# Plain fp32 products in place of split ones, on a ring of ten weight chunks, in a hybrid attention and convolution layer

## What was changed

- Every product but those of keys and values is plain fp32: `raw` weights by fp32 x, one matmul a step, no cast, no subtraction, no adding of halves. GLU starts from x times the norm's weight and gets the row factor (`rsn`) after the product.
- The ring has 10 chunks instead of 5. Keys and values (12 chunks) keep the split; `wlo` is written over `raw`.
- Tokens are stored by residue mod 4 (token 4m + r at `[r, m]`), so that the tokens of a strided block lie side by side.
- GpSimd gives up its taps and its subtractions; all 248 taps are on VectorE, and a schedule by unit (`taps_in`) places them.
- Prompt attention keeps the values still (64 columns) and streams the probabilities, already divided by their sum, so no transpose of the output. Samples' scores go to row groups of 32, and their sum over nine sets is made in four column groups.
- 22 matmuls on zeros run ahead of the first product. The cache copies move behind the last key chunks.

```diff
-NRAW, NW = 5, 4
+NRAW, NW = 10, 3
-XCOLS = [(C_GLU, TOK), (652, C_GLU), (436, 652), (218, 436), (0, 218)]
+XM = [(M_OWN, MS), (168, 224), (112, 168), (56, 112), (0, 56)]
...
-        def products2(u, steps, chunks):
-            n = width(u)
-            for x, c in enumerate(chunks):
-                part = steps[KT * x:KT * x + KT]
-                pe.wait_ge(s_hi, c + 1)
...
-                    T.matmul(bank(u, 2 * n), wh, xx, start=x == 0 and i == 0, stop=False)
-                lo_ready(pe, c)
-                for i, (_, wl, _, xh) in enumerate(part):
-                    mm = T.matmul(bank(u, n), wl, xh, start=False, stop=x == len(chunks) - 1 and i == len(part) - 1)
+        def plain(u):
+            kind, i, chunks = UNITS[u]
+            nk = {"down": FT, "att": 2}.get(kind, KT)
+            for k in range(nk):
+                n = chunks[k // KT]
+                if k % KT == 0 and u:
+                    landed(pe, n)
...
+                x = {"ub": xw, "ua": xw, "q": xn, "gb": xn, "ga": xn, "co": cx, "att": ox, "out": ht, "fg": nx, "fu": nx, "down": ax}[kind]
+                o = k * 512 + i % 4 * P if kind == "att" else k % KT * P
+                mm = T.matmul(bank(u), raw[n % NRAW][:, o:o + P], x[:, k, :], start=k == 0, stop=k == nk - 1)
...
-                    c0, st = VBLOCKS[g][b]
-                    tok, m = slice(c0, c0 + st * (P - 1) + 1, st), P
...
-                    T.matmul(out, xhi[:, k, tok], whi[c][:, f], start=k == 0, stop=False)
-                    T.matmul(out, xhi[:, k, tok], wlo[c][:, f], start=False, stop=False)
-                    mm = T.matmul(out, xlo[:, k, tok], whi[c][:, f], start=False, stop=k == KT - 1)
+                r, m0 = VBLOCKS[g][b]
+                th, tl = xhi[:, :, r, m0:m0 + P], xlo[:, :, r, m0:m0 + P]
...
+                T.matmul(out, th[:, k], hi, start=k == 0, stop=False)
+                T.matmul(out, th[:, k], lo, start=False, stop=False)
+                mm = T.matmul(out, tl[:, k], hi, start=False, stop=k == KT - 1)
...
             elif kind == "fg":
-                if i >= 2:
-
-                    dve.wait_ge(s_act, i - 1)
-                else:
+                if i == 0:
                     dve.wait_ge(s_nrs, 1)
-                add_halves(u, sil[i % 2][:, :])
-                dve.drain()
-                V.tensor_tensor(sil[i % 2][:, :], sil[i % 2][:, :], rs2[:, :], ALU.mult).then_inc(s_zf, 1)
+                dve.wait_ge(s_unit, u + 1)
+                V.tensor_tensor(sil[i % 2][:, :], bank(u), rs2[:, :], ALU.mult).then_inc(s_fd, 1)
+                dve.drain().then_inc(s_zf, 1)
...
+def taps_in(s):
+    for to, n in ((KT, 0), (12, 3), (U_Q, 1), (U_K0, 1), (U_V0, 3), (U_GB, 5), (U_K1, 1), (U_V1, 7), (U_K2, 8), (U_V2, 10)):
+        if s < to:
+            return n
+    return 8
...
-                T.matmul(o, w[0], vblock(0)[:, f], start=True, stop=False, skip_group_check=True)
+                    mm = T.matmul(ps[rows, 7, c0:c0 + n], vblock(v)[:, f], pt[:, h * NPB + b, q0:q0 + n], start=start, stop=stop, skip_group_check=True)
```

More of the change, by code:

```diff
@@ L45 @@
 NGLU = TOK - C_GLU
-XCOLS = [(C_GLU, TOK), (652, C_GLU), (436, 652), (218, 436), (0, 218)]
[L47 to L61, removed]
+NR = 4
+MS = TOK // NR
+MP = MS + 1
+M_OWN = C_OWN // NR
+MO = OWN // NR
+XM = [(M_OWN, MS), (168, 224), (112, 168), (56, 112), (0, 56)]
+XW = 56 * NR
+NX = len(XM)
+KF = (M_OWN - 32, M_OWN - 128, 0)
+KL = [MP - f for f in KF]
+KPIECES = [[(192, MP)], [(178, MP), (96, 178)], [(172, MP), (86, 172), (0, 86)]]
+VBLOCKS = [["before", "own"], [(r, M_OWN - 128) for r in range(NR)] + ["own"], [(r, P * h) for r in range(NR) for h in range(2)]]
+V_ORDER = [[0, 1], [0, 1, 2, 3, 4], [1, 3, 5, 7, 0, 2, 4, 6]]
 VB0 = (0, 2, 7)
@@ L80 @@
 NCHUNK = DOWN0 + 3 * KT
-NRAW, NW = 5, 4
[L82 to L87, removed]
+NRAW, NW = 10, 3
+KV_CHUNKS = [KV0[g] + i for g in range(NG) for i in range(4)]
 UNITS = []
@@ L116, with first @@
 NBANK = 4
-BY_ACT = ("v",)
+BY_ACT = ("v", "gb", "ga")
 LAST_UNIT = [max(u for u in range(NU) if n in UNITS[u][2]) for n in range(NCHUNK)]
[L121 to L126, removed]
+AT_UNIT = {(kind, i): u for u, (kind, i, _) in enumerate(UNITS)}
 NORMS = [u for u in range(NU) if UNITS[u][0] in "qk"]
-FIRST = {k: next(u for u in range(NU) if UNITS[u][0] == k) for k in ("q", "k", "v", "gb", "ga", "co", "att", "out", "fg", "down")}
+def first(kind):
+    return next(u for u in range(NU) if UNITS[u][0] == kind)
@@ L299, in build @@
+    s_h, s_nsq, s_nx, s_nmean, s_nrs, s_zf, s_sil, s_act = (
+        sem(n) for n in ("s_h", "s_nsq", "s_nx", "s_nmean", "s_nrs", "s_zf", "s_sil", "s_act"))
     s_cache, s_out = sem("s_cache"), sem("s_out")
@@ L337, in width, with bank, xmean_at, by_residue @@
         if kind == "k":
-            c0, c1 = KPIECES[i[0]][i[2]]
-            return c1 - c0
+            m0, m1 = KPIECES[i[0]][i[2]]
+            return NR * (m1 - m0)
         return GW if kind == "v" else OS
+    def bank(u, n=None):
+        return ps[:, u % NBANK, 0:width(u) if n is None else n]
+    def xmean_at(i):
+        w = NGLU if i == 0 else XW
+        return ps[:, 6 + i % 2, 0:w]
+    def by_residue(x):
+        return x.rearrange("p (r m) -> p r m", r=NR)
+    def before(x):
+        return x[:, :, :].rearrange("p k (r m) -> p k r m", r=NR)[:, :, :, M_OWN - 32 - XM[1][0]:]
     def over_tiles(x, n=OS):
@@ L511, in head_mean @@
             T.matmul(ps[:, 4 + q % 2, 0:w], headmean[:, :], sq[q % 2][:, 0:w], start=True, stop=True).then_inc(s_ksum, 1)
-        def products(out, steps, chunks):
-            for i, (wh, _, xh, xl) in enumerate(steps):
-                T.matmul(out, wh, xh, start=i == 0, stop=False)
-                T.matmul(out, wh, xl, start=False, stop=False)
-            for n in chunks:
-                lo_ready(pe, n)
-            for i, (_, wl, xh, _) in enumerate(steps):
-                mm = T.matmul(out, wl, xh, start=False, stop=i == len(steps) - 1)
-            return mm
@@ L609, in ln_mean, with values @@
-        def ln_mean():
-            pe.wait_ge(s_conv, 1)
-            pe.wait_ge(s_convp, 1)
-            for k in range(KT):
-                mm = T.matmul(ps[:, 7, 0:OS], allmean[:, :], conv[:, k, :], start=k == 0, stop=k == KT - 1)
-            mm.then_inc(s_lmean, 1)
+        def values(u):
+            kind, (g, b), chunks = UNITS[u]
+            kv = [KV_CHUNKS.index(c) for c in chunks]
+            m = P if b < len(VBLOCKS[g]) else DS
+            if m == DS:
+                th, tl = xhi[:, :, :, MS - 1], xlo[:, :, :, MS - 1]
+            elif VBLOCKS[g][b] == "own":
+                pe.wait_ge(s_xo, 1)
+                th, tl = xoh, xol
+            elif VBLOCKS[g][b] == "before":
+                pe.wait_ge(s_xb, 1)
+                th, tl = xbh, xbl
+            else:
+                r, m0 = VBLOCKS[g][b]
+                th, tl = xhi[:, :, r, m0:m0 + P], xlo[:, :, r, m0:m0 + P]
+            out = ps[0:m, u % NBANK, 0:GW]
+            for k in range(KT):
+                c, f = k // 4, slice(k % 4 * GW, (k % 4 + 1) * GW)
+                hi, lo = whi[kv[c] % NW][:, f], wlo[chunks[c] % NRAW][:, f]
+                if k % 4 == 0:
+                    pe.wait_ge(s_lo, kv[c] + 1)
+                T.matmul(out, th[:, k], hi, start=k == 0, stop=False)
+                T.matmul(out, th[:, k], lo, start=False, stop=False)
+                mm = T.matmul(out, tl[:, k], hi, start=False, stop=k == KT - 1)
+            mm.then_inc(s_unit, 1)
@@ new lines, in keys @@
+        def keys(u):
+            kind, (g, x, p), chunks = UNITS[u]
+            n = chunks[0]
+            kv = KV_CHUNKS.index(n)
+            if u == U_K0:
+                pe.wait_ge(s_pad, 1)
+            pe.wait_ge(s_xlo, (2, 4 if p else 2, NX)[g])
+            pe.wait_ge(s_lo, kv + 1)
+            m = slice(*KPIECES[g][p])
+            out = bank(u)
+            for k in range(KT):
+                hi, lo = whi[kv % NW][:, k * P:(k + 1) * P], wlo[n % NRAW][:, k * P:(k + 1) * P]
+                T.matmul(out, hi, xhi[:, k, :, m], start=k == 0, stop=False)
+                T.matmul(out, hi, xlo[:, k, :, m], start=False, stop=False)
+                mm = T.matmul(out, lo, xhi[:, k, :, m], start=False, stop=k == KT - 1)
+            mm.then_inc(s_unit, 1)
@@ L700, in attend_sample, with sum_sample @@
             pe.wait_ge(s_spt, 1)
+            for i in range(SETS + NG):
+                o = ps[32 * (i % 4):32 * (i % 4) + 32, 5, 0:GW]
+                w, v = (pst[:, i, :], vc[:, i, :]) if i < SETS else (pstn[:, i - SETS, :], vs[:, i - SETS, :])
+                mm = T.matmul(o, w, v, start=i < 4, stop=i >= SETS + NG - 4, skip_group_check=True)
+            mm.then_inc(s_sO, 1)
+        def sum_sample():
+            pe.wait_ge(s_osb, 1)
+            pe.wait_ge(s_quarters, 1)
             n = DS * NH
@@ L726, in _, with norm_mean @@
+            mm.then_inc(s_sO, 1)
+        def norm_mean():
+            pe.wait_ge(s_nsum, KT - 1)
```

(198 more changed lines are left out.)

1074 lines of the change are left out of this document (441 added, 633 removed).

## The program it belongs to

```python
xn = rms_norm(x, w);  z = xn @ w_in            # -> q, k, v (12 heads of 64), ua, ub, ga, gb
q = rms_norm(q, q_norm_w);  k = rms_norm(k, k_norm_w)
u = ua * sigmoid(ub)
# branch A: windows (128, 512, 2048) with dilations (1, 4, 16), 4 heads each,
#           merged by their softmax denominators, then 256 -> D
a = o_att @ w_att
# branch B: causal depthwise conv of width 31, LayerNorm, swish, D -> D
cb = silu(layer_norm(conv(u), ln_w, ln_b)) @ w_conv_out
h = sigmoid(ga) * a + sigmoid(gb) * cb;  x = x + h @ w_out
gu = rms_norm(x, w_ffn) @ w_gate_up            # 1024 -> 2 x 2816
y = x + (silu(g) * up) @ w_down                # also returned: K/V windows, conv tails
```

## Baseline

| | |
|---|---|
| time, median | 539.37 us |
| span of the profiled execution (slowest core) | 537.1 us; cores 530.3 to 537.1 |
| busy: PE / DVE / ACT / POOL | 461.1 / 398.6 / 231.7 / 251.4 us |
| mean granted TensorE clock, dies | 0.929, 0.925 |
| HBM read, written | 83.78 MB, 7.08 MB |
| 20 to 40 us | 288 GB/s, DMA share 0.95 |
| 240 to 260 us (values of the last group) | PE busy 20.0 of 20 us, DVE 5.6, 1 GB/s |
| 300 to 360 us (attention, co, att, out) | PE busy 53.3 of 60 us, clock 0.81 |
| 400 to 480 us (feed-forward) | PE busy 68.5 of 80 us, DVE 72.6, ACT 38.2, POOL 37.7; 206 GB/s |
| 500 to 520 us (down) | PE busy 20.0 of 20 us, 275 GB/s, DMA share 0.93 |
| convolution tap on DVE, x180 | least 336 ns, median 346 ns, longest 3685 ns, from 123.0 to 240.5 us |
| cast of a chunk on ACT, x136 | 1028 ns |

### Profiler output for the unedited kernel

One profiled execution on the slowest core, in us unless ns is written; L12 is line 12 of the kernel. 1 busy time (PEld: TensorE's weight loads), 2 busy tenths in 40 slices (PEclk: granted clock), 3 DMA queues, 4 the chain that ended last, 5 costly groups with the idle time before them and its releaser, 6 DMA issues.

```text
span 537.1 us, 8356 instructions; the slowest of 8 cores (530.3 to 537.1 us)
## 1 busy us (share of the span) xinstructions
PE 461.1 (86%) x3086; PEld 427.4 (80%) x3086; DVE 398.6 (74%) x628; ACT 231.7 (43%) x360; POOL 251.4 (47%) x148
## 2 busy tenths in 40 slices
PE   1887676696899999899999999869888888888997
PEld 0886566596789999799967799769787777777997
DVE  2757988978999999991025773759689899998643
ACT  3534575564263024210138631346453544535452
POOL 0536627443588868810011241135335455454865
PEclk9979978896799999899997998759899999999999
DMA  7994444961599274100057353335467766665893
GB/s 206 294 293 134 169 156 142 126 193 67 153 214 250 88 119 129 40 0 2 0 135 264 119 163 114 117 117 173 139 202 213 213 202 204 213 209 178 251 282 116
DMA packets 31088, 85.92 MB, mean 160 GB/s; under 512 B 6052, under 2 KB 12836, under 8 KB 30648
## 3 DMA queue, kind: packets, MB, share of 16 engines
q1 hardware_dynamic: 31048, 85.39, 54.8%
HBM read 83.78 MB, written 7.08 MB: 169 GB/s over the span
## 4 chain that ended last, share of the span: by engine, by line
DVE 31%; PE 27%; DVEq 14%; ACT 10%; issue 5%; DMA 5%; SPq 3%; POOL 2%; ACTq 1%
DVE conv L1016 11%; DVE sil L1124 7%; DVEq L1123 6%; ACT whi L777 6%; DMA raw<-weights 5%; PE ps L539 5%; PE ps L542 5%; DVE wlo L966 4%; PE ps L569 3%; PE ps L571 3%; PE ps L570 3%; POOL wlo L449 2%; PE ps L635 2%; DVEq L1011 2%; DVE xs L972 1%
## 5 line engine op out<-in xcount | busy, mean ns | idle before, releaser
L449 POOL TENSOR_TENSOR wlo<-raw,whi 128x1024 fp32r<-128x1024 f32 (+1 forms) x70 | 175.4, 2512 | 262.2 <-ACT whi L777 261.6
L777 ACT CAST whi<-raw 128x1024 fp32r<-128x1024 f32 (+1 forms) x136 | 136.3, 1028 | 27.2 <-DMA raw<-weights 26.8
L966 DVE TENSOR_TENSOR wlo<-raw,whi 128x1024 fp32r<-128x1024 f32 (+1 forms) x66 | 94.7, 1436 | 55.7 <-ACT whi L777 54.7
L1016 DVE SCALAR_TENSOR_TENSOR conv<-ubuf,vec,conv 128x128 f32<-128x128 f32 x180 | 95.3, 590 | 4.1 <-issue 0.7
L539 PE MATMUL ps<-xo,whi 128*128 128x264 f32 (+1 forms) x304 | 59.6, 348 | 14.4 <-ACT whi L777 9.1
L539 PE MATMUL ps<-nx,whi 128*128 128x264 f32 x352 | 54.3, 296 | 13.3 <-ACT whi L777 11.1
L539 PEld LDWEIGHTS ps<-xo,whi 128*128 128x128 f32 x304 | 51.6, 229 | 17.7 <-issue 12.9
L539 PEld LDWEIGHTS ps<-nx,whi 128*128 128x128 f32 x352 | 46.5, 192 | 15.9 <-issue 13.2
L542 PE MATMUL ps<-xo,wlo 128*128 128x132 f32 (+1 forms) x304 | 46.9, 305 | 12.7 <-DVE wlo L966 9.3
L542 PEld LDWEIGHTS ps<-xo,wlo 128*128 128x128 f32 x304 | 44.8, 224 | 15.9 <-DVE wlo L966 10.9
L569 PE MATMUL ps<-whi,xhi 128*128 128x256 f32 (+1 forms) x144 | 53.0, 368 | 2.6 <-DVE kT L1004 2.6
(11 more groups left out here) (165 smaller groups left out, 751.6 us busy)
## 6 DMA issues: line engine op xcount, KB each, us to landing
raw<-weights SPq DMA_DIRECT2D x128, 512.0 KB, 4.4
kvs<-cache SPq DMA_DIRECT2D x7, 584.0 KB, 15.5
raw<-weights SPq DMA_DIRECT2D x8, 384.0 KB, 5.1
xs<-x SPq DMA_DIRECT2D x2, 872.0 KB, 9.0
kcT<-kcT SPq DMA_DIRECT2D x1, 1152.0 KB, 9.1
vc<-vc SPq DMA_DIRECT2D x1, 1152.0 KB, 12.9
kvs<-cache SPq DMA_DIRECT2D x1, 1016.0 KB, 12.4
xs<-x SPq DMA_DIRECT2D x1, 864.0 KB, 15.3
```

Source lines behind the costliest of these rows:

```text
L449: G.tensor_tensor(wlo[n % NW][:, 0:w], raw[n % NRAW][:, 0:w], whi[n % NW][:, 0:w].bitcast(F32), ALU.subtract).then_inc(s_lop, 1)
L777: A.copy(whi[n % NW][:, 0:w], raw[n % NRAW][:, 0:w]).then_inc(s_hi, 1)
L966: V.tensor_tensor(wlo[n % NW][:, 0:w], raw[n % NRAW][:, 0:w], whi[n % NW][:, 0:w].bitcast(F32), ALU.subtract).then_inc(s_lod, 1)
L1016: V.scalar_tensor_tensor(dst, src, w, dst, ALU.mult, ALU.add)
```

## Timing with the edit

Faster: a run takes 30.3% less time than it did.

The changed kernel takes 376.22 us (median of 4 runs, 373.82 to 386.27) against 538.81 us (4 runs, 535.79 to 539.54). The ratio is 0.6974, 95% interval 0.6938 to 0.7009; the run of 386.27 us, in which two cores had a granted clock of 0.922, is not in it, and the times of the experiments leave such executions out too, but on the third chip, where every execution had a lowered clock on one die at least. The profiled execution spans 372.0 us.

A forecast was written before the change was run, and what follows sets the result against it. Transfers were to bound GLU, VectorE queries to values, transfers and TensorE almost together the feed-forward. Start 12, GLU 45, queries to values 135, gates to output 85, feed-forward 124: 401 us, plus 9 of waits: 410, range 385 to 440.

The forecast's parts named there:

- The feed-forward, forecast at 124 us with down: Last two stages: 66 chunks' worth at 1.8 us a chunk, transfers and PE ending almost together, 124 us against 161.
- That casts and subtractions hold the stretch, and not the products: Feed-forward of the kernel before: preparing the products, not the products themselves, holds it at 2.57 us a chunk.
- That GpSimd's subtraction holds VectorE up: Feed-forward before: GpSimd subtracts every second chunk (2.5 us); the VectorE product sil x rs beside it takes 1.96 us.
- The value blocks, 34 us: Twelve of fifteen blocks, 96 steps, lose the stride of four: a set of three matmuls 0.36 instead of 0.71 us.
- Queries to values, 135 us: Between GLU and the last gate: bound by VectorE, whose 248 taps, norms and splits give some 135 us.
- GLU, 45 us held by transfers: GLU stage after the start: 45 us, set by transfers.
- Gates to output product, forecast at 85 us: Stage between the values and the feed-forward: 85 us, where before it took about 115.
- Start, 12 us: Start of the kernel, first term of the sum: 12 us.
- 9 us of waits added at the end: Added for waits to the stage sum of 401 us, giving 410 us.
- The way to slower: Long four-pass streams: TensorE granted 1.2 GHz, 900-odd plain products cost 0.44 us each, about 550 us; slower given 0.02.

## Afterwards

### Why the prediction was wrong in size and right in direction

It forecast 410 us, 385 to 440; 376 was measured. The profiled spans are 537.1 and 372.0 us.

**The main cause.** Before, the preparation of TensorE's operands set the pace of the feed-forward's gate and up products and, by the trace, of GLU, q and the branch gates too: a cast on ScalarE and a subtraction on VectorE or GpSimd for every weight chunk. The change takes that away for 124 of 136 chunks (the loads of the page are 128 and 8; the 130 given ahead of the prediction is a miscount). For the gate and up products, 36 of the 165 us, this is shown by experiment: they went from 115.4 to 79.4 us, and with the casts, subtractions and waits put back, but the products left plain, they took 115.9 us. The form of the product is worth little there: the two split matmul groups without a wait take 1.91 us a chunk (in the branch gates' chunks of before, 1.94 and 1.88 us apart), the plain one 1.80. For GLU, q and the branch gates the same cause is only argued, from the traces: between 15 and 147 us of the kernel before, TensorE waited 22 us for casts and subtractions of chunks, and no such wait is left after.

Second, the tokens of the strided value blocks now lie side by side: with eight of the twelve blocks put back to a stride of 16 bytes the kernel took 395.2 us, 22 us for those blocks, which makes 33 for twelve. Third, the attention's own matmuls fell from about 39 to 18 us (sum of their groups in the two traces); no run took that apart. Fourth, TensorE's mean granted clock rose from 0.929 to 0.995 over the whole span. At the old clock 7% of 537 us, 38 us, is the most that this can be worth (an estimate); it overlaps the stages above, and no run took it apart.

**The feed-forward, forecast at 124 us with down: right, 121.5.** That casts and subtractions hold the stretch, and not the products, was the right step. That GpSimd's subtraction holds VectorE up was right as well: a VectorE product of two SBUF tiles took 2.07 us beside it and 0.30 without it. What the forecast missed is how this becomes the pace: the in-order queues of ScalarE and VectorE wait for each other in turn, in a loop of 5.23 us for two chunks, with VectorE 71% and ScalarE 41% busy. When GpSimd's subtractions were given to VectorE, the hold was gone, but the loop had one more subtraction in it, 4.70 us, and the stretch still took 103.5 us.

**The value blocks, 34 us: right, 35.0.**

**Queries to values, 135 us: right number (137.3), wrong holder, so the number was luck.** The forecast had VectorE's taps hold that stage. The trace has TensorE busy 20.0 of 20 us from 120 to 180 us, and VectorE 18 to 19: TensorE holds most of it, and VectorE is only just behind.

**GLU, 45 us held by transfers: too long, 38.4.** The forecast took the 288 GB/s of the kernel before, from 20 to 40 us, as the ceiling. After, the rate is 328 to 336 GB/s from 20 to 60 us. The transfers are as busy as before (DMA share 0.99), and TensorE's 128 products of 162 columns are busy for 36.4 of the 38.4 us.

**Gates to output product, forecast at 85 us: the step that failed, 65.9.** It is 19 of the 38 us by which the forecast, 410, missed the span. It started from about 115 us before, where the traces say 102.4 (271.9 to 374.3): that is 12.6 of the 19. And it took off 30 us where 36.5 went, without a term for the attention's parts between the products. They shrank too: the scores of prompt tokens fell from 11.0 to 4.2 us, the weighing of values from 10.8 to 4.5, the weighing for the samples from 8.3 to 2.6, and the clock of the stage rose from 0.85 to 1.00. Products (24 chunks at 1.80, 3.6 for att) and 18.5 us of attention and norm sums make 65.3. With 65.9 in its place the forecast would have been 391 us, and a range as wide would have held the measured time.

**Start, 12 us, and 9 us of waits added at the end: 8.9, and no such addition.** TensorE was idle for 11 us in all, the start and the end of the kernel included, and the stages measured above hold that already. These two are 12 of the 38 us, GLU 7, the feed-forward 3, and the queries to values take 2 back.

**The way to slower, TensorE at its low level of 1.2 GHz under the plain products: did not come.** Its own terms, 900 products at 0.22 us more each, make some 200 us over the forecast and not the 140 that its 550 us stand for. What did come is another and milder thing: on another chip the changed kernel took 405.7 us, 29 us more, and on four of its eight cores the clock of the feed-forward was a steady 0.81, neither 2.4 nor 1.2 GHz. In the first measurement it was 0.995.

**What the forecast did not weigh: the ring.** Ten chunks are part of the gain. With five the kernel took 426 us at best, and with five and every x load and copy issued five chunks earlier 430.5 us beside 405.7 for the changed kernel on the same chip. The feed-forward did not feel it (79.4 us with five as with ten); the stages with x loads and cache copies did.

### What to carry to other kernels

Before counting matmuls, look for work that only prepares operands, and put it alone into the fast kernel: if the time goes back up, the products were not the matter. Compare its queues with those of the old trace before calling it the same cost, for equal times can be chance. An engine at 70% can hold a kernel when its in-order queue and another's wait for each other in turn; add up the loop. A run that moves work off one engine onto another prices both at once. When a change makes TensorE the path, cost every stage by its matmuls, the small ones of the attention too, start each stage from its measured time, and give the time for more than one clock, since it now hangs on it.

### What the runs showed of the hardware

- A 128-column stationary operand of fp32r with tokens 16 bytes apart loads in 331 ns in the trace of before, contiguous in 188; matmuls of 256 columns then start 0.236 instead of 0.118 us apart.
- A plain fp32 product of 132 columns takes 0.224 us at full clock, against 0.13 and 0.106 us for the 264- and 132-column fp32r pair, start to start.
- The same program had a granted clock of 0.995 on one chip; on another it had 0.81 in the plain fp32 feed-forward on four cores and 0.86 to 0.87 on the other four, 376 against 406 us. The values' fp32r stretch, as dense, kept 1.00 on all eight. Dense and plain fp32 is not enough to lower it (1.00 on the first chip), and 0.81 there was a steady value, with every matmul at 309 to 312 ns instead of 276. The kernel before took 539 us on both. So the gain of the change is 30% on one chip and 25% on the other.
- A VectorE product of two SBUF tiles of 132 columns took 2.07 us while GpSimd subtracted a chunk, and 0.30 us without GpSimd; one that reads PSUM took 0.29 us beside it.
- With all eight cores loading, transfers reached 336 GB/s on the profiled core (40 to 60 us after; 319 to 327 on three others), where the kernel before never had more than 294 in its first 60 us.
